# A hybrid decoder step: the prompt's compression, twelve cache pieces and paired key turns placed elsewhere

## The chip, the core and the metric

The kernel runs on one core of one Trainium2 chip. The metric is device microseconds for one launch of the whole program, the median of several runs. Of the core's engines, the text calls TensorE PE, VectorE DVE, ScalarE ACT, GpSimd POOL and SyncE SP, as the profile does. SP and POOL issue most of the DMAs, each on a queue of its own.

## What is computed

The reference is one inference step of a two-layer trunk (all float32), for a prompt of 256 tokens and for 8 sequences of 8 new tokens each with 2048 tokens of history. Layer one joins dilated attention (A) and a convolution module (B); layer two is sparse attention (C) with three branches. All tokens, 256 + 64 = 320, go through the projections together. What matters here:

```python
# A: three groups of 8 heads, head size 128
A_GROUPS = ((128, 1), (512, 4), (2048, 16))          # window, dilation
kidx = qidx[:, None] - steps[None, :]                # steps = 0, dil, 2 dil, ... win
s = einsum('bqhd,bqjhd->bqhj', q, k[kidx]) * scale + bias
# its caches come back shifted: full[:, full.shape[1] - keep:]
new_a = concatenate([a_hists[g], stack([k, v])], axis=1)[:, -keep:]

# C: compressed keys and values, for the prompt and for each sequence's history
ch = x.reshape(b, n_ch, 16, 2, 128)
blocks = concatenate([ch[:, :-1], ch[:, 1:]], axis=2) + pos     # 32 tokens each
h = silu(einsum('bnlgd,lde->bnge', blocks, w1) + b1)            # 32 taps
return einsum('bnge,ed->bngd', h, w2)
# compressed branch, the 16 best blocks of 64 it points at, and a window of 512
```

Most of the output bytes are the A caches of the 8 sequences, copied with a shift of 8 tokens from the old caches. The kernel cuts that copy into 176 DRAM-to-DRAM pieces of about 1 MB, which any stage can issue.

## The kernel before, in words

Five functions run one after another, each a block in which every engine has its own program and all engines meet at the end: `block_even_in` (first projection, bias tables, the convolution module), `block_attend_a` (dilated attention), `block_even_out_odd_in` (two projections), `block_attend_c` (sparse attention) and `block_final` (last projection and norm). I call them stage 1 to 5; `block_attend_c` is also the sparse stage.

**Projections.** A weight group is four quarters of 1 MB, loaded by SP in order; ACT rounds a quarter (L391), DVE makes the remainder (L447), and PE multiplies high and low parts with all 320 tokens (L329, L335). A counter, `proj.hi_used`, says which quarter PE is done with. Stage 1 has 26 such groups.

**Cache pieces.** `PIECES = [100, 60, 16]` (L159) says how many of the 176 pieces stages 1, 3 and 5 send. In stage 1 POOL sends them by `send(groups)` (L607 to L617): for every quarter of a named group it waits until PE has used that quarter and issues one piece. POOL's program there is one list in order: `send((1, 2, 3))`, two loads, `send((4, 5, 6))` (L624), a wait for the bias tables (`tab_done`), the 4 MB of pointwise weights (L626), eight small copies (L628), a wait for the stored tables, two copies that spread the tables into Toeplitz form in DRAM, 3 MB and 2 MB (L631, L632), `send((7,))` (L633), nine stores, `send(range(8, 21))` (L638). What stands behind a wait in this list waits with it, and all of its DMAs share POOL's queue.

**Dilated attention.** Keys arrive as rows (one tile holds 128 history tokens of one group, 8 heads), so PE must transpose ("turn") them before it can multiply. A quad is half a tile, four heads: `quad_turn` (L1161) does four transposes into one of two PSUM banks `kps`, ACT (even quads) or DVE (odd quads) copies the bank into one of two SBUF buffers `ktt` (`evac_k`, L1133 to L1141), and `quad_score` (L1173) multiplies (8 instructions in the profile's timeline where two quads run together). `scores` (L1183) turns quad q+1 ahead of the scores of quad q. There are 26 quads for each of 8 sequences. The 13 key tiles and the 13 value tiles of a sequence have one SBUF buffer each: SP reloads a key tile for the next sequence once PE has turned it (L1046), a value tile once PE has multiplied with it (L1052).

**Sparse attention.** For each sequence PE's `body(b)` takes 32 steps (`STEPS`): it works on attention of sequence b and meanwhile compresses the history of sequence b+1: it turns raw pages (`turn_raw`, L2393), does the taps (L2403) and the second product. `body(-1)`, with `attend=False`, only compresses sequence 0; ahead of it stand four raw turns, `turn_raw(0, j)`. The last, `body(NB - 1, make=False)`, has no sequence to compress. There, in steps 12 to 27, PE does the prompt's compression instead: 128 tap products (`prompt.taps`, L1985) four at a time per step, and in step 31 the second product (`prompt.second`, L1992). Among the same steps lies the end of the attention: after ACT's exps (L2367) the probabilities of the selected blocks are turned (L2445), copied out (L2320) and multiplied with the values (L2486), in five rounds, one buffer after another:

```python
VALUES_AT = {14: 0, 22: 1, 24: 2, 26: 3, 28: 4, 30: 5}
TURNS_AT = {**{n: n for n in range(TP)}, 12: TP, 20: TP + 1, 22: TP + 2, 24: TP + 3, 26: TP + 4, 28: TP + 5}
```

The prompt's tokens for this (`xkp`, 512 KB) are loaded by SP in `prompt.loads` (L1907), after the last raw pages; POOL permutes them (L1940).

**The prompt's heads.** After the last body PE runs `prompt.heads` (L1997): 16 head steps, software-pipelined over PE, ACT and DVE, counted by `pv_done`, which starts at 2. POOL's `rows` (L1942) waits for the first of them and then issues 54 DRAM-to-DRAM copies of new key and value rows (L1949, L1951), and waits for all to land before the stage can end.

The change touches `PIECES`, POOL's list in stage 1, `evac_k`, `quad_score` and `scores` in stage 2, `prompt_c` and `block_attend_c` in stage 4, and two numbers in `block_final`.

## Time and profile before

| | us |
|---|---|
| median of 3 runs | 2530.29 |
| lowest and highest | 2525.19, 2531.0 |
| the profiled execution | 2523.0 |
| its span | 2521.4 |
| stage 1, dilated attention, two projections, sparse stage, last stage (in the span) | 875, 349, 476, 670, 151 |
| PE busy in the span | 2309.8 (92%) |
| mean granted clock of PE | 0.951 |

The span is what the profiler recorded on the core; the execution's own time is 1.6 us longer. The profiled execution is 7.3 us below the median. Rows of the timeline give start and duration of a group of neighbouring instructions alike, the engine, the line in the kernel, the operation, output and inputs, their number, and in brackets how long the engine stood idle before and what it waited for. PEclk is the granted TensorE clock as a share of 2.4 GHz, and the DMA share is the mean busy share of the core's 16 DMA engines. A name with a q at its end (SPq, POOLq) is an engine's issue of DMAs.

### The profile page before, as it was taken

The numbers are of one execution on the slowest core, as the hardware profiler recorded it, in microseconds if no ns is written. First come the engines' busy times: TensorE is split into PE (matmuls) and PEld (weight loads), VectorE is DVE, ScalarE is ACT, GpSimd is POOL, SyncE is SP. The second block draws the span as 40 slices with busy tenths as digits, with TensorE's granted clock in tenths as the row PEclk, the third lists the DMA queues.
The fourth block names the chain that finished last, engine by engine and source line by source line (L and its number), as shares of the span: only waits on it lengthen the run. The fifth ranks groups of instructions, "written<-read, shape, count | busy, mean of one in ns | idle before, by whom it ended". The sixth has DMA issues, their size and how long they took to land. (4 is left out here: it accounts for less than half of the span.)

```text
span 2521.4 us, 49291 instructions
## 1 busy us (share of the span) xinstructions
PE 2309.8 (92%) x18768; PEld 2081.5 (83%) x18768; DVE 1272.8 (50%) x2337; ACT 732.4 (29%) x1061; POOL 343.4 (14%) x574
## 2 busy tenths in 40 slices
PE   8999899999999679999599999976999999988697
PEld 7999899999989647677599999975888888776597
DVE  4337589985547434344346347720333433437543
ACT  5222122223223122222233223211333333224333
POOL 1001100000000122221035010003000000112022
PEclk9999899999999879999799999997999999969799
DMA  8988989988779699999888999976655445613595
GB/s 278 311 300 285 378 302 318 318 300 300 242 271 334 214 376 365 393 397 352 305 311 292 329 330 368 320 260 167 212 194 180 167 167 166 211 40 102 182 345 202
DMA packets 248066, 686.17 MB, mean 272 GB/s; under 512 B 34010, under 2 KB 67330, under 8 KB 244848
## 3 DMA queue, kind: packets, MB, share of 16 engines
q1 hardware_dynamic: 195408, 396.67, 45.6%
q0 software_dynamic: 25920, 251.03, 27.9%
q10 hardware_dynamic: 26624, 36.91, 4.1%
q8 instruction: 78, 1.28, 0.2%
q14 instruction: 36, 0.29, 0.0%
HBM read 631.32 MB, written 250.80 MB: 350 GB/s over the span
## 5 line engine op out<-in xcount | busy, mean ns | idle before, releaser
L391 ACT CAST w_hi<-w 128x2048 fp32r<-128x2048 f32 x176 | 335.6, 1909 | 796.3 <-PE zb L329 233.8
L329 PE MATMUL zb<-xh,w_hi 128*128 128x320 f32 x1664 | 499.2, 313 | 15.9 <-ACT w_hi L391 13.4
L329 PE MATMUL zb<-xl,w_hi 128*128 128x320 f32 x1664 | 495.9, 311 | 0.0
L447 DVE TENSOR_TENSOR w_lo<-w,w_hi 128x2048 fp32r<-128x2048 f32 x180 | 418.3, 2327 | 143.7 <-ACT w_hi L391 131.4
L329 PEld LDWEIGHTS zb<-xh,w_hi 128*128 128x128 f32 x1664 | 317.8, 191 | 19.8 <-issue 10.3
L329 PEld LDWEIGHTS zb<-xl,w_hi 128*128 128x128 f32 x1664 | 316.8, 190 | 0.2
L335 PE MATMUL zb<-xh,w_lo 128*128 128x320 f32 x1664 | 260.9, 308 | 0.0
L2403 PE MATMUL spc<-xtc,cmp_w 128*128 128x254 f32 x1024 | 252.2, 383 | 0.7 <-ACT xtc L2331 0.7
L335 PEld LDWEIGHTS zb<-xh,w_lo 128*128 128x128 f32 x1664 | 248.3, 187 | 0.2 <-DVE w_lo L447 0.2
L329 PE MATMUL zc<-xh,w_hi 128*128 128x320 f32 x704 | 207.9, 310 | 2.0 <-DVE xT L456 1.4
L329 PE MATMUL zc<-xl,w_hi 128*128 128x320 f32 x704 | 207.2, 309 | 0.0
L2403 PEld LDWEIGHTS spc<-xtc,cmp_w 128*128 128x128 f32 x1024 | 182.5, 192 | 22.1 <-issue 3.8
L1170 PE MATMUL kps<-ident,ka 128*128 128x128 f32 x832 | 138.2, 292 | 15.2 <-DMA ka<-in_cache_a_kv 15.2
L2331 ACT COPY xtc<-spc 128x512 f32<-128x512 f32 x128 | 75.0, 586 | 249.3 <-PE spc L2393 249.3
L1141 DVE COPY ktt<-kps 128x512 f32<-128x512 f32 x104 | 71.9, 691 | 145.2 <-PE kps L1170 145.2
L616 POOL DMA_DIRECT2D out<-in_cache_a_kv x100 | 49.0, 490 | 688.3 <-PE zb L329 688.3
L1170 PEld LDWEIGHTS kps<-ident,ka 128*128 128x128 f32 x832 | 91.4, 144 | 56.0 <-issue 39.8
L329 PEld LDWEIGHTS zc<-xh,w_hi 128*128 128x128 f32 x704 | 132.1, 188 | 2.8 <-issue 2.7
L329 PEld LDWEIGHTS zc<-xl,w_hi 128*128 128x128 f32 x704 | 132.1, 188 | 0.1
L461 DVE TENSOR_TENSOR z<-zb,rx 128x320 f32<-128x320 f32 x104 | 50.0, 492 | 146.5 <-PE zb L335 141.0
L335 PE MATMUL zc<-xh,w_lo 128*128 128x320 f32 x704 | 111.9, 312 | 3.3 <-DVE w_lo L447 3.3
L1141 ACT COPY ktt<-kps 128x512 f32<-128x512 f32 x104 | 61.0, 586 | 181.0 <-PE kps L1170 181.0
(432 smaller groups left out, 3496.7 us busy)
## 6 DMA issues: line engine op xcount, KB each, us to landing
out<-in_cache_a_kv POOLq DMA_DIRECT2D x144, 960.0 KB, 6.7
w<-in_w_in_even SPq DMA_DIRECT2D x104, 1024.0 KB, 8.0
ka<-in_cache_a_kv SPq DMA_DIRECT2D x24, 2048.0 KB, 19.2
va<-in_cache_a_kv SPq DMA_DIRECT2D x24, 2048.0 KB, 23.2
w<-in_w_in_odd SPq DMA_DIRECT2D x44, 1024.0 KB, 8.2
sel<-in_cache_c_kv SPq DMA_DIRECT2D x128, 256.0 KB, 5.4
out<-in_cache_a_kv POOLq DMA_DIRECT2D x32, 1008.0 KB, 6.7
raw<-in_cache_c_kv SPq DMA_DIRECT2D x120, 256.0 KB, 4.1
```

Source lines behind the costliest of these rows:

```text
L329: ins = pe.matmul(self.banks[c][:, 0:T], self.hi[:, q % 2, j, c * P:(c + 1) * P], x[:, q * self.kq + j, :], start=(q == 0 and j == 0 and m ...
L335: ins = pe.matmul(self.banks[c][:, 0:T], self.lo[:, q, j, c * P:(c + 1) * P], self.xh[:, q * self.kq + j, :], start=False, stop=(q == self ...
L391: act.copy(self.hi[:, q % 2, :, :], self.wt[:, q % 4, :, :]).then_inc(self.hi_ready, 1)
L447: dve.tensor_tensor(self.lo[:, q, :, :], self.wt[:, q, :, :], self.hi[:, q % 2, :, :], ALU.subtract).then_inc(self.lo_ready, 1)
L461: dve.tensor_tensor(self.z[:, c, :], self.banks[c][:, 0:T], self.scale, ALU.mult).then_inc(self.z_ready, 1)
L616: pool.dma_start(*pieces[sent + n]).then_inc(copied, 16)
L1141: copy(ktt[:, q % 2, :], kps[q % 2][:, :]).then_inc(sem, 1)
L1170: ins = pe.transpose(kps[q % 2][:, j * P:(j + 1) * P], kt[g][:, r, h * HD:(h + 1) * HD], k.ident[:, :])
L2331: act.copy(xt[:, 2 * kv:2 * kv + 2, :, chunks:chunks + 2 * n].rearrange("p g l (u n) -> p u (g l) n", n=n), xr[:, :].rearrange("p (u c n) ...
L2403: ins = pe.matmul(hb[i][:, 0:CG * NCS], cmp.w1[:, i, l, :], xt[:, 2 * i:2 * i + 2, l % CS, l // CS:l // CS + NCS], start=(l == 0), stop=(l ...
```

## The change

- Stage 1 sends 88 pieces rather than 100: none for the quarters of groups 5, 6 and 7. So `send((7,))` is gone from behind the Toeplitz copies, and the pointwise weights come behind group 4's pieces.
- The twelve pieces go to the sparse stage: `rows` issues one after each of the first twelve head steps and only then the 54 row copies; it waits for all to land.
- Dilated keys: `ktt` has four buffers, quads q+2 and q+3 are turned ahead of the scores of q and q+1, and a copy into a buffer waits for the scores of quad q−4 rather than q−2. The PSUM banks stay two.
- The prompt's compression moves from the last body to the beginning of the sparse stage. Its tokens are SP's first load there; DVE permutes them as its first work; PE does 16 tap records ahead of each of the four raw turns; ACT's two exps stand before the first exp of sequence 0; DVE finishes ahead of `keys(0)`; the second product is in step 28 of `body(-1)`; DVE copies the results right after `keys(0)`; and PE waits for them before `body(0)`. The tokens lie in SBUF where later the scores `s` lie, and the products in other PSUM banks.
- The last body has no prompt work left, and the heads no longer wait for it.

```diff
@@ -156,7 +156,7 @@
...
-PIECES = [100, 60, 16]
+PIECES = [88, 60, 12, 16]
@@ -621,7 +621,7 @@
...
-                sent += send((4, 5, 6))
+                sent += send((4,))
                 pool.wait_ge(tab_done, len(rounds))
@@ -630,7 +630,6 @@
...
                 pool.dma_start(k.toe_c, dram_ap(k.tab_c, P - 1, [(FW, CH), (-1, P), (1, NP)])).then_inc(toe_stored, 16)
-                sent += send((7,))
                 pool.wait_ge(c_evac, 4)
@@ -992,7 +991,7 @@
...
-        ktt = k.sb("ktt", [P, 2, 4 * P])
+        ktt = k.sb("ktt", [P, 4, 4 * P])
@@ -1137,8 +1136,8 @@
...
                     eng.wait_ge(turned, b * NQUAD + (q + 1))
-                    wait(eng, score_tiles, b * NQUAD + (q - 1))
-                    copy(ktt[:, q % 2, :], kps[q % 2][:, :]).then_inc(sem, 1)
+                    wait(eng, score_tiles, b * NQUAD + (q - 3))
+                    copy(ktt[:, q % 4, :], kps[q % 2][:, :]).then_inc(sem, 1)
@@ -1177,18 +1176,21 @@
...
-                        ins = pe.matmul(sps[column_tile(h), g * P:(g + 1) * P], qz[:, z_block(g, r, h)], ktt[:, q % 2, j * P:(j + 1) * P],
+                        ins = pe.matmul(sps[column_tile(h), g * P:(g + 1) * P], qz[:, z_block(g, r, h)], ktt[:, q % 4, j * P:(j + 1) * P],
...
                 def scores(b, head=True):
                     quad_turn(b, 0)
+                    quad_turn(b, 1)
                     pe.wait_ge(qz_ready, b * 7 + 7)
                     wait(pe, max_done, b * 1)
-                    for q in range(NQUAD):
-                        if q + 1 < NQUAD:
-                            quad_turn(b, q + 1)
+                    for q in range(0, NQUAD, 2):
+                        for ahead in (q + 2, q + 3):
+                            if ahead < NQUAD:
+                                quad_turn(b, ahead)
                         quad_score(b, q)
+                        quad_score(b, q + 1)
                         if q == 8 and head:
                             head_values(b - 1)
@@ -1744,7 +1746,7 @@
...
-                pieces = stage_pieces(k, 2)
+                pieces = stage_pieces(k, 3)
@@ -1864,16 +1866,16 @@
...
-    hidden = (sps[0][:, 0:512], sps[0][:, 512:1024])
-    second_k, second_v = sps[1][:, 0:P], sps[1][:, P:P + CKV]
+    hidden = (sps[1][:, 512:1024], tps[0])
+    second_k, second_v = tps[1][:, 0:P], tps[1][:, P:P + CKV]
@@ -1902,9 +1904,13 @@
...
+    copied = k.sem("copied_p")
+
+    def tokens(sp):
+        sp.dma_start(xk[:, :, :], k.z2[C_KC:C_KC + 2 * CKV, 0:NP].rearrange("(c p) t -> p c t", p=P)).then_inc(in_, 16)
+
     def loads(sp):
         sp.wait_ge(raw_free[0], raw_free[1])
-        sp.dma_start(xk[:, :, :], k.z2[C_KC:C_KC + 2 * CKV, 0:NP].rearrange("(c p) t -> p c t", p=P)).then_inc(in_, 16)
@@ -1934,13 +1940,11 @@
...
-        pool.wait_ge(xt_free[0], xt_free[1])
-        pool.wait_ge(in_, 16)
-        for c in range(4):
-            pool.tensor_copy(xp[:, c, :, :], xk[:, c, :].rearrange("p (n l) -> p l n", l=CS)).then_inc(xp_ready, 1)
 
     def rows(pool):
-        pool.wait_ge(pv_done, 3)
+        for n, piece in enumerate(stage_pieces(k, 2)):
+            pool.wait_ge(pv_done, 3 + n)
+            pool.dma_start(*piece).then_inc(copied, 16)
@@ -1952,6 +1956,7 @@
...
         pool.wait_ge(rows_out, 16 * n_rows)
+        pool.wait_ge(copied, 16 * PIECES[2])
@@ -1998,7 +2003,6 @@
...
             pe.wait_ge(sem, value)
-        pe.wait_ge(kc_ready, 2)
         pe.wait_ge(kv_in, 64)
@@ -2046,6 +2050,11 @@
...
+    def permute(dve):
+        dve.wait_ge(in_, 16)
+        for c in range(4):
+            dve.tensor_copy(xp[:, c, :, :], xk[:, c, :].rearrange("p (n l) -> p l n", l=CS)).then_inc(xp_ready, 1)
...
-    def dve(dve):
+    def keep(dve):
         dve.wait_ge(w2_done, 1)
         dve.tensor_copy(kc[:, :], second_k[:, 0:CG * NCP]).then_inc(kc_ready, 1)
         dve.tensor_copy(vc[:, :], second_v[0:NCP, :]).then_inc(kc_ready, 1)
+
+    def dve(dve):
         dve.wait_ge(gates_in, 32)
@@ -2123,20 +2134,19 @@
...
-        xk = k.sb("xkp", [P, 4, NP])
...
+        k.sb("raw_rest", [P, 4 * NP])
...
-        xp = k.sb("xpp", [P, 4, CS, NP // CS])
...
-        s = k.sb("s_sc", [P, NSC])
+        with nc.sbuf_tensor("s_sc", [P, NSC], F32) as s:
+            pass
+        xk = k.sb("xkp", [P, 4, NP])
+        xp = k.sb("xpp", [P, 4, CS, NP // CS])
+        k.sb("s_rest", [P, NSC - 8 * NP])
@@ -2244,6 +2258,7 @@
...
+                prompt.tokens(sp)
                 load_first(sp, 0)
@@ -2345,6 +2360,8 @@
...
                             if not attend:
                                 act.wait_ge(cmp.ready, 2)
+                                for i in range(2):
+                                    prompt.hidden_exp(act, i)
                             hidden_exp(b + 1, 0)
@@ -2367,9 +2384,6 @@
...
-                        if not make and n in (13, 15):
-                            prompt.hidden_exp(act, (n - 13) // 2)
@@ -2538,10 +2552,8 @@
...
-                        elif 12 <= n < 28:
-                            prompt.taps(pe, (n - 12) // 8, (n - 12) % 8 * 4, 4)
-                        elif n == 31:
-                            prompt.second(pe)
+                            if not attend and n == 28:
+                                prompt.second(pe)
@@ -2557,9 +2569,11 @@
...
                 for j in range(NRK):
+                    prompt.taps(pe, j // 4, j % 4 * 8, 8)
                     turn_raw(0, j)
                 body(-1, attend=False)
                 pe.wait_ge(small_in, 128)
+                pe.wait_ge(prompt.compressed, 2)
                 body(0, first=True)
@@ -2660,11 +2674,7 @@
...
-                    else:
-                        prompt.hidden_dve(dve, 0)
                     ev(15)
-                    if not make:
-                        prompt.hidden_dve(dve, 1)
@@ -2677,10 +2687,14 @@
...
+                prompt.permute(dve)
                 cmp.dve(dve, ob)
                 dve.wait_ge(small_in, 128)
                 dve.tensor_scalar(qs[:, :, :], qs[:, :, :], SCALE, None, ALU.mult).then_inc(scaled, 1)
+                for i in range(2):
+                    prompt.hidden_dve(dve, i)
                 keys(0)
+                prompt.keep(dve)
```

## Rows read from the trace of the kernel before

**Rows 1.** Busy us (instructions) per engine, granted clock, DMA share, GB/s: the sparse stage.

```profile
1700.00:2370.00 670.00, 611.02 (x4444) 498.97 (x4444) 274.46 (x900) 198.03 (x530) 65.98 (x143) 0.92 0.49 155
```

**Rows 2.** The same columns, two stretches of the first stage.

```profile
245.00:283.00 38.00, 38.00 (x264) 37.69 (x263) 27.44 (x53) 7.64 (x4) 9.73 (x18) 1.00 1.03 384
283.00:330.00 47.00, 34.59 (x195) 33.64 (x194) 26.24 (x60) 9.51 (x5) 2.17 (x5) 0.82 0.95 352
```

**Rows 3.** Waits in 283 to 330: us in total, times, longest.

```profile
ACT w_hi L391 <- DMA w<-in_w_in_even: 43.0, 5, 14.3
```

**Rows 4.** DMA issues in 240 to 300: line, count, KB each, median us to landing.

```profile
w<-in_w_in_even SPq DMA_DIRECT2D x8, 1024.0 KB, 23.2
```

**Rows 5.** The page's DMA issues, whole run, same columns.

```profile
out<-in_cache_a_kv POOLq DMA_DIRECT2D x144, 960.0 KB, 6.7
w<-in_w_in_even SPq DMA_DIRECT2D x104, 1024.0 KB, 8.0
```

**Rows 6.** Windows of the second stage, columns as in rows 1.

```profile
1005.00:1165.00 160.00, 156.68 (x2743) 114.25 (x2734) 66.18 (x173) 46.83 (x93) 38.82 (x69) 1.00 1.03 395
1185.00:1195.00 10.00, 9.56 (x285) 8.57 (x288) 5.19 (x18) 2.94 (x7) 0.00 (x0) 1.00 0.45 146
```

**Rows 7.** Timeline of PE, end of the sparse stage's last pass.

```profile
2200.19 1.87 PE L1985 MATMUL spc<-xpp,cmp_w 128*128 128x30 f32 x16
...
2215.26 3.46 PE L1985 MATMUL spc<-xpp,cmp_w 128*128 128x30 f32 x16
2218.65 1.97 PE L2486 MATMUL ob<-sel,pttc 128*64 128x128 f32 x16
2220.56 1.11 PE L2445 MATMUL xsb<-ident,s_sc 128*128 128x128 f32 x4
...
2239.02 0.64 PE L2484 MATMUL ob<-vnc,pttc 8*64 8x128 f32 x4
```

**Rows 8.** Timeline of ACT there: the first exp of the selected branch.

```profile
2204.66 0.72 ACT L2367 ACTIVATE s_sc<-s_sc,st_sc 128x512 f32<-128x512 f32 x1 [3.69 <-DVEq L2655]
```

**Rows 9.** Timeline of DVE there: a copy out of PSUM.

```profile
2215.51 0.69 DVE L2320 COPY pttc<-xsb 128x512 f32<-128x512 f32 x1 [10.94 <-PE xsb L2445]
```

**Rows 10.** Window of that end, columns as in rows 1.

```profile
2200.00:2240.00 40.00, 39.50 (x236) 36.72 (x234) 7.85 (x22) 5.17 (x13) 0.00 (x0) 0.53 0.00 1
```

**Rows 11.** Waits of PE in 1707 to 1737, columns as in rows 3.

```profile
PE spc L2393 <- DMA raw<-in_cache_c_kv: 18.0, 4, 6.0
```

**Rows 12.** Timeline of POOL (start, us, line, operation, idle before), first stage.

```profile
238.81 0.49 POOL L616 DMA_DIRECT2D out<-in_cache_a_kv  x1 [6.55 <-PE zb L329]
239.29 0.93 POOL L626 DMA_DIRECT2D wide<-in_conv_pw_w  x1
```

**Rows 13.** Timeline of PE, second stage.

```profile
898.46 1.11 PE L1170 MATMUL kps<-ident,ka 128*128 128x128 f32 x4
...
973.57 1.04 PE L1170 MATMUL kps<-ident,ka 128*128 128x128 f32 x8
...
975.26 0.65 PE L1170 MATMUL kps<-ident,ka 128*128 128x128 f32 x4
...
976.18 0.66 PE L1170 MATMUL kps<-ident,ka 128*128 128x128 f32 x4
```

**Rows 14.** Timeline of SP, second stage: key loads of two sequences, three apart.

```profile
1019.41 17.80 SPq L1046 DMA_DIRECT2D ka<-in_cache_a_kv  x4
...
1137.65 12.05 SPq L1046 DMA_DIRECT2D ka<-in_cache_a_kv  x4
```

**Rows 15.** Window of the sparse stage's beginning, columns as in rows 1.

```profile
1700.00:1740.00 40.00, 17.73 (x172) 12.21 (x173) 0.42 (x1) 4.90 (x9) 19.70 (x40) 0.59 0.74 157
```

**Rows 16.** Window of the first twelve head steps, columns as in rows 1.

```profile
2259.00:2338.00 79.00, 63.55 (x406) 51.73 (x404) 61.31 (x321) 34.04 (x155) 27.78 (x54) 0.96 0.36 105
```

**Rows 17.** Timeline of PE: the prompt's twelfth head step ends.

```profile
2336.46 1.16 PE L2024 MATMUL ob<-ptpc,vvp 128*128 128x128 f32 x8
```

**Rows 18.** Timeline of SP: the last stage's first issue.

```profile
2370.17 0.36 SPq L1733 DMA_DIRECT2D gcol<-in_final_norm  x1
```

More of the change, by code:

```diff
@@ L1771, in _ @@
                 pool.wait_ge(y_last, 16)
-                pool.wait_ge(copied, 16 * PIECES[2])
+                pool.wait_ge(copied, 16 * PIECES[3])
             @block.scalar
@@ L1864, with prompt_c @@
 NSC = O_C + NCS
-Prompt = namedtuple("Prompt", "loads tables stores queries rows hidden_exp act taps second heads hidden_dve dve")
-def prompt_c(k, cmp, tiles, sps, tps, ops, raw_free, xt_free, banks_free):
+Prompt = namedtuple("Prompt", "tokens loads tables stores queries rows hidden_exp act taps second heads compressed permute hidden_dve keep dve")
+def prompt_c(k, cmp, tiles, sps, tps, ops, raw_free, banks_free):
     q_all, xk, kk, v, tab, q, xp, sc, cmask, gr, hh, he, kc, vc, pt, pc, st = tiles
     ot = q_all
-    hidden = (sps[0][:, 0:512], sps[0][:, 512:1024])
-    second_k, second_v = sps[1][:, 0:P], sps[1][:, P:P + CKV]
+    hidden = (sps[1][:, 512:1024], tps[0])
+    second_k, second_v = tps[1][:, 0:P], tps[1][:, P:P + CKV]
     xp_ready, in_, kv_in, gates_in, rows_out = k.sem("pc_xp_ready"), k.sem("pc_in"), k.sem("pc_kv_in"), k.sem("pc_gates_in"), k.sem("rows_a_out")
@@ L2111, in dve @@
         steps(dve, step)
-    return Prompt(loads, tables, stores, queries, rows, hidden_exp, act, taps, second, heads, hidden_dve, dve)
+    return Prompt(tokens, loads, tables, stores, queries, rows, hidden_exp, act, taps, second, heads, kc_ready, permute, hidden_dve, keep, dve)
 def block_attend_c(nc, k):
@@ L2138, in block_attend_c @@
         pc_p = k.sb("pcpc", [NCP, CG, 2, P])
-        k.sb("xt_rest", [P, 4 * PAST - 4 * NP - CG * (2 * 3 * NP + 6 * P + 2 * P)])
+        k.sb("xt_rest", [P, 4 * PAST - CG * (2 * 3 * NP + 6 * P + 2 * P)])
         qs = k.sb("qsc", [P, CH, NS])
@@ L2200, in block_attend_c @@
                                    pt_p, pc_p, k.sb("stpc", [P, CG, 2, 4, 3])),
-                          sps, (scb, xs, mb), ob, (raw_turned, NB * NR), (h_done, 2 * NB), ((s_evac, 5 * NB), (o_ready, NB)))
+                          sps, (scb, xs, mb), ob, (raw_turned, NB * NR), ((s_evac, 5 * NB), (o_ready, NB)))
         def page_of(eng, b, pg):
```

## The prediction

> **What bounds the kernel now.** I read the stages first, then each place that the diff touches. By count TensorE bounds it; in the sparse stage, for one, it is busy 611 of 670 us with the DMAs at 0.49 [rows 1]. But the places that the diff touches have other limits. In the first stage there is a hole: between 283 and 330 us TensorE is busy 34.59 of 47 us at a granted clock of 0.82, where the 38 us before are solid at 1.00 [rows 2]. ScalarE's wait for the weight loads ends last there, 43.0 us in five waits, the longest 14.3 [rows 3], since a 1 MB weight load takes 23.2 us to land around that time [rows 4] against 8.0 over the whole run [rows 5]; the DMA share stands at 1.03 and 0.95 [rows 2]. So that hole is the DMAs'. The second stage looks like TensorE's (156.68 of 160 us busy) and is as much the DMAs': share 1.03 at 395 GB/s [rows 6]. At the end of the sparse stage's last pass TensorE does the prompt's taps between two steps of a serial chain, at half clock [rows 7 to 10], and at that stage's beginning it stands idle for raw pages [rows 11].
>
> **Part A, cache pieces out of stage 1.** At full clock the 34.59 busy us at 0.82 are 28.4 us of work, so 47 − 28.4 = 18.6 us are lost in that stretch [rows 2]. What fills the queue there is POOL's: 4 MB of pointwise weights at 239.29, right behind a piece at 238.81 and with no wait of their own [rows 12], then 5 MB of Toeplitz tables, with pieces of 960 KB around them, one per quarter of a weight group (6.55 + 0.49 = 7.04 us [rows 12]). The change takes twelve of these pieces away: eight ahead of the pointwise weights, so that they and the tables can go out up to 8 x 7.04 = 56 us earlier, and four behind them. The 9 MB then compete with the weight stream alone (1.05 MB per 7.04 us, 149 GB/s). At the 384 GB/s moved in 245 to 283 [rows 2], 235 GB/s are left, and 9.4 MB are through in 40 us, before the pieces of group 8 come. The 38 us from 245 show that such a stretch of full DMA costs TensorE nothing while its buffers last (38.00 of 38.00 busy [rows 2]). I take 16 of the 18.6 us back and leave 2.6 for the burst: **−16**, bounds −18.6 and 0 (the burst only moves).
>
> **Part B, turns in pairs.** One quad period is 976.18 − 975.26 = 0.92 us, a turn 0.65 of it, so that its scores add 0.27; two turns together take 1.04 [rows 13]. A pair of quads is then some 1.04 + 2 x 0.27 = 1.58 instead of 1.84: 0.26 for each of 13 pairs in 8 sequences, 27 us if TensorE were the bound. But the loads of the keys start every (1137.65 − 1019.41)/3 = 39.4 us [rows 14] with the DMAs at 1.03 [rows 6]; at 395 GB/s that is 15.6 MB per sequence, and none of it goes away. A faster TensorE waits for keys. What can be won is where the DMAs have room: 1185 to 1195, share 0.45 [rows 6], where loads wait for TensorE to free the tiles: 10 x 0.55 = 5.5 us. **−5**, nearest to that row; bounds −27 and +2 (the second turn ahead of each sequence's first score, 1.04 − 0.65 = 0.4 us, in some of the sequences).
>
> **Part C, the last pass.** Removed: 128 tap records on the path. Sixteen take 1.87 us at full clock and 3.46 at half [rows 7]. Without them, what is left from the first exp's end at 2204.66 + 0.72 = 2205.4 [rows 8] is serial: turn 1.11, copy out 0.69 [rows 9], values 1.97 [rows 7], then the next turn. Four such steps are 15.1 us and a short last one some 2.2 (a turn of half size, a copy, one set of values), so the values end at 2222.7 instead of 2239.66 (2239.02 + 0.64 [rows 7]): −17.0. At full clock turn and values halve: 4 x 2.23 + 1.4 = 10.3, end 2215.7, −24. The clock was 0.53 there with TensorE busy 39.50 of 40 us [rows 10]; with gaps between the steps I see no reason for it to rise. The Trainium skill, "TensorE: Matmul & The Clock Gate", section "HAM oscillation — how this bites in real kernels", says that TensorE waits between bursts of matmuls bring the clock down; by it the taken-out taps, which fill the gaps today, would cost clock, and the end is the −17.0 one, not −24. The copies of the compressed keys and values before the first prompt head go too, some 0.5. **−17.5**, bounds −14 (0.8 us more of handover per step) and −24.
>
> **Part C, the front.** Added: the same 128 taps, 8 x 1.87 = 15 us at full clock or 27.7 at half, ahead of the raw turns; a second product and two exps. The cover is TensorE's idle time there, 18.0 us in four waits for raw pages [rows 11], in steps of up to 6.0. Only the last eighth lies behind the last raw pages (+1.9), and the second product with its exps adds 1.5. The prompt's tokens, 0.52 MB, now go first on SP's queue: at the 157 GB/s of this stretch [rows 15] every raw page comes 3.3 us later, TensorE's wait with it. Against that, TensorE is busy 17.73 us at 0.59 there [rows 15]; with taps in the gaps the clock may rise sooner, which I price at −3.5 (about half of 17.73 x 0.41 = 7.3). The permutation moves to VectorE, busy 0.42 of 40 us there [rows 15], and is hidden by the wait for raw pages; uncovered it is at most 2.8 (four copies, each of half the elements of the 0.69 us one [rows 9]). The new wait of TensorE before the first body, behind which all of that sequence's attention is queued, I price at nothing: the second product stands in step 28 of 32, and the taps of the last steps cover VectorE's two copies; without that cover they are the 0.5 from above. 3.3 + 1.9 + 1.5 − 3.5: **+3**, bounds 0 and +11 (half clock throughout: 27.7 − 18.0, and the second product).
>
> **Part C, POOL.** Twelve pieces, one per head step, are hidden beneath the heads (DMA share 0.36 there [rows 16]). But the 54 row copies, 27.78 us of POOL's issue [rows 16], now wait for the twelfth of 16 steps, which ends at 2336.46 + 1.16 = 2337.6 [rows 17]; with the piece's own issue (0.5) and 6.7 to land [rows 5] POOL ends at 2372.6. The next stage's first issue by SP stands at 2370.17 [rows 18]: **+2.5**, bounds 0 and +5 (a piece still ahead of the last rows for part of its 6.7).
>
> **Sum.** −16 − 5 − 17.5 + 3 + 2.5 = −33. The profiled execution is 2523.0 us, its span 2521.4, and 7.3 below the median of the runs, 2530.3. So 2490 on the profiled execution's scale, and 2530.3 − 33 = **2497 us** as a median.
>
> **Rivals.**
> 1. *The stall stays in stage 1.* Speaks for it: the weights and tables alone are 9.4 MB on the queue that also held the pieces, and weight loads took 23.2 us to land beside it [rows 4]. Against: the first 38 us of such a stretch cost nothing [rows 2]. The Trainium skill, "DMA: Bandwidth & Descriptors", section "Queues, rings and completion order", says that each DMA engine goes in turns between the queues that have work, packet by packet; by it a weight load is slowed whenever POOL's queue holds anything, however little. The burst would cost then what it costs now, but for the four pieces behind it: 3.9 of the 16.5 MB that 47 us at 352 GB/s move [rows 2], so 18.6 x 3.9/16.5 = 4.4 us. Part A would be −4, the sum −21: 2509 us.
> 2. *The front and the end cost more.* Taps at half clock between raw turns (+11 rather than +3) and rows late behind the pieces (+5): the sum −22.5, 2508 us. For it: the clock of 0.59 [rows 15].
> 3. *Slower: pairs drain the K tiles and the clock falls.* In the second stage TensorE would catch up with the loads in each sequence and wait within it, and turn at half clock afterwards: a turn of four is 1.11 at 898.46, right after a wait for keys, against 0.66 [rows 13], so a quad costs about 1.6 for 0.92. At +0.67 each, 50 of the 208 quads eat the other parts' 33 us; all would be +139, from which the 33 go. With half the quads so, +70 − 33: 2567 us. Against: the loads set the pace already, so time lost to the clock is at first only the waiting.
>
> **How the numbers follow.** My forecast 0.62, rival 1 0.17, rival 2 0.15, rival 3 0.06. The range: the bounds put the forecast's own case between about −46 (24 us for the last pass, 15 for the second stage, the rest as taken) and −22; rivals 1 and 2 reach to −21, and some of both to −17: 2484 to 2513. 0.3% is 7.6 us, about what a measurement of this kernel can tell from no change. Of rival 3 two thirds end slower by more than that; rivals 1 and 2 together come near no change. Faster 0.91, same 0.05, slower 0.04.
>
> **What would show it.** Right: the stretch of stage 1 around 283 to 330 with TensorE solid at 1.00 and weight loads landing in about 8 us; stage 2 shorter by 5 at an unchanged 395 GB/s, with TensorE idle for keys; the last pass's values ending some 17 us earlier after the exps, at half clock, with no taps; no tap set waiting at the front except for its tokens, raw waits shorter by 15. Wrong: weight loads still landing in 20 us once the pointwise weights are out; turns of 1.1 us in the middle of the second stage; a second stage shorter by 20 or more, which would mean that the loads were not its bound; POOL's rows as the last thing in the sparse stage by more than 5 us.

## The result and the profile after

The changed kernel takes 2509.76 us in the median of five runs (2507.77 to 2510.94) beside 2530.29 for the kernel before (2521.89 to 2533.6): the ratio is 0.9934, with a 95% interval of 0.9913 to 0.9955. It is faster, by about 0.7%, or half of the 1.3% that I forecast; the time itself lies inside the range. The profiled execution is 2507.77 us, its span 2506.1 against 2521.4, so 15.3 us are to be found where the sum said 33. (The medians lie 20.5 us apart: the profiled execution before was 7.3 us below its median, the one after 2.0.)

Stage for stage, from the first instruction of one to the first of the next (us):

| | stage 1 | dilated attention | two projections | sparse stage | last stage |
|---|---|---|---|---|---|
| before | 875.6 | 348.7 | 476.2 | 669.7 | 151.2 |
| after | 858.1 | 345.4 | 476.5 | 675.5 | 150.6 |
| difference | −17.5 | −3.3 | +0.3 | +5.8 | −0.6 |
| forecast | −16 | −5 | 0 | −12 | 0 |

Stage 1 and the dilated attention did nearly what the sum said. The sparse stage got longer instead of shorter, and the whole miss is in it. I cut it at five marks: its first instruction, the first tap of a history (L2403 before, L2417 after), the first exp of the selected branch in the last pass, the first product of the prompt's heads, the end of the last one, and the next stage's first issue.

| | front | middle | tail of the last pass | heads | end |
|---|---|---|---|---|---|
| before | 36.3 | 467.8 | 38.2 | 122.6 | 4.7 |
| after | 45.4 | 468.1 | 20.9 | 120.7 | 20.3 |
| difference | +9.1 | +0.3 | −17.3 | −1.9 | +15.6 |
| forecast | +3 | 0 | −17.5 | 0 | +2.5 |

**What went right.** Windows of the kernel after, columns as in rows 1 (busy us of TensorE, its weight loads, VectorE, ScalarE and GpSimd, then clock, DMA share, GB/s): the weights' burst and the hole of stage 1, the middle of the dilated attention, the front and the tail of the sparse stage.

```profile
205.00:245.00 40.00, 38.33 (x242) 35.82 (x242) 29.06 (x35) 8.54 (x7) 7.49 (x11) 0.91 0.94 333
283.00:330.00 47.00, 47.00 (x323) 47.00 (x322) 40.74 (x94) 11.51 (x6) 3.42 (x7) 1.00 0.91 317
985.00:1145.00 160.00, 145.10 (x2680) 120.87 (x2670) 65.30 (x169) 45.63 (x90) 38.79 (x69) 0.96 1.03 392
1694.00:1725.00 31.00, 30.24 (x144) 29.84 (x144) 0.00 (x0) 4.36 (x8) 6.12 (x12) 0.50 0.62 129
2194.00:2212.00 18.00, 13.76 (x90) 9.97 (x90) 2.42 (x7) 3.61 (x10) 0.00 (x0) 0.50 0.00 0
```

Where [rows 2] had 34.59 us of TensorE at 0.82, all 47 are busy at 1.00. The pointwise weights go out at 207.75 and the tables at 216.43, 32 us earlier than in [rows 12] and not 56, since the bias tables are ready only then; no piece is behind them until 277.63 (timeline of POOL, after, then the weight loads among the DMA issues in 207 to 250):

```profile
207.75 0.93 POOL L626 DMA_DIRECT2D wide<-in_conv_pw_w  x1 [38.66 <-PE rb L778]
...
216.43 1.65 POOL L631 DMA_DIRECT2D toe_a<-tab_a  x1 [3.89 <-DMA tab_hw<-y]
...
277.63 0.53 POOL L616 DMA_DIRECT2D out<-in_cache_a_kv  x1 [19.99 <-PE zb L329]
```

```profile
w<-in_w_in_even SPq DMA_DIRECT2D x5, 1024.0 KB, 16.4
```

Beside this burst a weight load takes 16.4 us to land, twice the usual [rows 5], and TensorE waits for none of them: in 207 to 283 its only wait is 1.4 us for ScalarE.

In the dilated attention TensorE is now busy 145.10 of 160 us where it was 156.68, and the DMAs move 392 GB/s at a share of 1.03 as before [rows 6]: TensorE became faster and waits. In the waits of TensorE over the stage, its wait for key loads is 34.6 us in eight (before: 15.2 in three):

```profile
PE kps L1169 <- DMA ka<-in_cache_a_kv: 34.6, 8, 6.7
```

The tail is the serial chain of the prediction, at half clock throughout (timeline of TensorE, after). First turn, values, next turn, and the last values; nothing stands between them but the copies:

```profile
2194.45 1.09 PE L2459 MATMUL xsb<-ident,s_sc 128*128 128x128 f32 x4 [4.40 <-ACT s_sc L2384]
2196.32 1.98 PE L2500 MATMUL ob<-sel,pttc 128*64 128x128 f32 x16 [0.78 <-DVE pttc L2335]
2198.23 1.12 PE L2459 MATMUL xsb<-ident,s_sc 128*128 128x128 f32 x4
...
2211.00 0.64 PE L2498 MATMUL ob<-vnc,pttc 8*64 8x128 f32 x4
```

**What went wrong.** The front: there are eight raw turns, not the four I wrote ahead of the prediction, each behind 16 tap records (64 products, which the profile records as 128). The first set takes 1.97 us. Then TensorE waits 6.40 us for the first raw page, and from 1694.47 to 1724.7 a turn, a set, a turn, a set follow without a wait, each of these seven sets 3.46 us (timeline of TensorE, after). The granted clock is 0.50 over these 31 us, though TensorE is busy for 30.24 of them (window above).

```profile
1686.10 1.97 PE L1990 MATMUL spc<-xpp,cmp_w 128*128 128x30 f32 x16
1694.47 1.12 PE L2407 MATMUL spc<-ident,raw 128*128 128x128 f32 x4 [6.40 <-DMA raw<-in_cache_c_kv]
1695.38 3.46 PE L1990 MATMUL spc<-xpp,cmp_w 128*128 128x30 f32 x16
1698.65 1.09 PE L2407 MATMUL spc<-ident,raw 128*128 128x128 f32 x4
1699.54 3.46 PE L1990 MATMUL spc<-xpp,cmp_w 128*128 128x30 f32 x16
...
1725.38 2.06 PE L2417 MATMUL spc<-xtc,cmp_w 128*128 128x254 f32 x4 [0.68 <-ACT xtc L2346]
```

The end: the last product of the heads, POOL's twelfth piece and its last eight row copies, the DRAIN at the end of POOL's block (the rows by line give count, shortest, median and longest ns, and the first and last start), and the next stage's first issue.

```profile
2333.09 2.08 PE L2028 MATMUL ob<-ptpc,vvp 128*128 128x128 f32 x8
```

```profile
2307.44 0.49 POOL L1947 DMA_DIRECT2D out<-in_cache_a_kv  x1 [6.70 <-PE ob L2028]
...
2331.51 4.01 POOL L1955 DMA_DIRECT2D out<-kv  x8
```

```profile
L2229 POOLq DRAIN  x1: 10267/10267/10267, 2343.9 to 2343.9; - x1
...
L2229 SPq DRAIN  x1: 13/13/13, 2344.2 to 2344.2; - x1
```

```profile
2355.43 0.36 SPq L1735 DMA_DIRECT2D gcol<-in_final_norm  x1
```

TensorE is through at 2335.2, SP at 2344.2. POOL's rows have landed at 2343.8, and then its DRAIN takes 10.27 us to 2354.2, with all other engines waiting at the barrier. Without it the stage would still have ended late: SP is through 9.0 us behind the last product, 3.4 in the kernel before (2368.9 for 2365.5), since its last store takes 8.0 us to land beside POOL's rows, there 2.4. In the kernel before, the DRAIN took 9.29 us, at 2293.3, beneath 70 us of heads:

```profile
L2215 POOLq DRAIN  x1: 9287/9287/9287, 2293.3 to 2293.3; - x1
```

### The profile page after: what moved, and what is told of

The parts are those of the page before. It is cut to its first block and busy times, and to the rows that moved or that the text cites. A ratio compares the mean times of both kernels' runs of the same rounds, so it can differ in the third digit from the quotient of the medians.

```text
span 2506.1 us, 49268 instructions
## 1 busy us (share of the span) xinstructions
PE 2283.6 (91%) x18768; PEld 2093.2 (84%) x18768; DVE 1274.9 (51%) x2341; ACT 732.9 (29%) x1061; POOL 340.9 (14%) x570
## 5 line engine op out<-in xcount | busy, mean ns | idle before, releaser
L2417 PE MATMUL spc<-xtc,cmp_w 128*128 128x254 f32 x1024 | 253.2, 384 | 0.7 <-ACT xtc L2346 0.7
L2417 PEld LDWEIGHTS spc<-xtc,cmp_w 128*128 128x128 f32 x1024 | 182.8, 192 | 22.6 <-issue 4.2
L1169 PE MATMUL kps<-ident,ka 128*128 128x128 f32 x832 | 122.5, 294 | 35.6 <-DMA ka<-in_cache_a_kv 34.6
L1169 PEld LDWEIGHTS kps<-ident,ka 128*128 128x128 f32 x832 | 97.5, 150 | 57.4 <-issue 44.4
L616 POOL DMA_DIRECT2D out<-in_cache_a_kv x88 | 43.2, 491 | 601.2 <-PE zb L329 601.2
```

What stands on the lines that cost most here:

```text
L616: pool.dma_start(*pieces[sent + n]).then_inc(copied, 16)
L1169: ins = pe.transpose(kps[q % 2][:, j * P:(j + 1) * P], kt[g][:, r, h * HD:(h + 1) * HD], k.ident[:, :])
L2417: ins = pe.matmul(hb[i][:, 0:CG * NCS], cmp.w1[:, i, l, :], xt[:, 2 * i:2 * i + 2, l % CS, l // CS:l // CS + NCS], start=(l == 0), stop=(l ...
```

## The experiments

My theory: the miss is two terms of the sparse stage, POOL's end (rows behind the last piece, their landing, then the DRAIN) and the taps at half clock in the front. Rivals: the pieces slow the heads or the rows by contention; the tokens' load makes the front longer; part A or B isn't worth what the two profiles make it seem. The same cuts for all kernels (us; one profiled execution each):

| kernel | span | stage 1 | dilated | sparse | front | middle | tail | heads | end |
|---|---|---|---|---|---|---|---|---|---|
| before | 2521.4 | 875.6 | 348.7 | 669.7 | 36.3 | 467.8 | 38.2 | 122.6 | 4.7 |
| after | 2506.1 | 858.1 | 345.4 | 675.5 | 45.4 | 468.1 | 20.9 | 120.7 | 20.3 |
| pieces_only | 2513.5 | 857.4 | 349.9 | 677.8 | 36.0 | 466.2 | 32.7 | 122.3 | 20.6 |
| front_and_pairs | 2511.5 | 877.0 | 346.5 | 659.2 | 44.8 | 467.7 | 20.9 | 121.1 | 4.7 |
| rows_first | 2505.5 | 858.7 | 345.6 | 673.6 | 45.7 | 467.8 | 20.9 | 134.6 | 4.7 |
| rows_merged | 2504.3 | 858.2 | 349.1 | 669.0 | 45.1 | 468.0 | 20.9 | 120.9 | 14.2 |
| no_taps | 2498.4 | 859.5 | 343.6 | 668.5 | 38.5 | 468.1 | 20.9 | 120.8 | 20.1 |
| v_slim_single | 2512.9 | 881.4 | 338.0 | 662.0 | 36.5 | 466.0 | 32.5 | 122.4 | 4.7 |
| v_slim_pairs | 2495.0 | 880.7 | 315.0 | 668.0 | 36.8 | 467.5 | 39.5 | 119.5 | 4.7 |
| rows_early | 2497.0 | 859.3 | 346.9 | 662.3 | 45.8 | 468.8 | 18.0 | 125.1 | 4.7 |
| seven_only | 2499.9 | 866.9 | 347.8 | 656.9 | 45.8 | 467.6 | 20.9 | 117.9 | 4.7 |
| taps_in_body | 2497.9 | 857.9 | 349.4 | 663.3 | 37.2 | 481.0 | 19.4 | 121.0 | 4.7 |
| end_early | 2480.6 | 847.3 | 345.5 | 660.3 | 45.3 | 468.8 | 20.9 | 120.6 | 4.7 |

One execution says little about a few us: stage 1 spreads from 857.4 to 859.5 over the seven kernels with the change's pieces there, and the dilated attention from 343.6 to 349.4 over the nine with pairs and all loads.

### The parts by themselves

Part A alone, on the kernel before (pieces_only): its edit is the `PIECES`, `send` and `rows` hunks of the diff.

> The kernel before with part A alone: twelve pieces from stage 1 to the heads, pieces ahead of the rows as in the change. Theory: stage 1 shorter by 17.5 us as in the changed kernel (the hole at 283 to 330 is gone), and the sparse stage longer by 15 to 16 at its end (rows, landing, DRAIN), so the span is 2521.4 - 17.5 + 15.5 = about 2519.5. Rival (pieces out of stage 1 are worth what they seem, and the loss at the end belongs to part C's earlier heads): the sparse stage is longer by less than 5, span about 2507.

Stage 1 fell to 857.4 and the end rose to 20.6, so POOL's end comes with part A, not with part C. The rival fell: +15.9 at the end is far from under 5, and the whole stage is 8.1 longer. The span is 6 under my number since the tail, in which nothing was changed, took 32.7 instead of 38.2: the prompt's taps run at half clock through most of it in both, but here the clock was back before the end (0.81 in its last 9 us). The four profiles with taps in the tail have 38.2, 32.7, 32.5 and 39.5; the nine without have 18.0 to 20.9. Over ten runs the ratio to before is 0.9968 (0.9946 to 0.9990).

Parts B and C without A (front_and_pairs): the same hunks undone on the changed kernel.

> The changed kernel without part A: all 100 pieces in stage 1, and the 54 rows after the first head step as before. Theory: stage 1 has its hole again, 874 to 875 us; the second stage 346; in the sparse stage the front is 46 and the end 3.9 as in the kernel before, the tail after the exps 21, so the stage is about 660 against 669.6: span about 2510, the part of the gain that is not part A's. Rival (the loss at the stage's end comes with part C, whose heads start earlier than POOL's work): an end of 15 or more after the last head step, stage at 670 or more.

As the theory has it, but for stage 1, 2 us above it: front 44.8, tail 20.9, end 4.7, sparse stage 659.2. Ratio 0.9963 (0.9942 to 0.9984) over ten runs. So each half of the change gave about a third of a per cent, and the two add up to the whole.

### POOL's end

The rows ahead of the pieces (rows_first):

```diff
     def rows(pool):
-        for n, piece in enumerate(stage_pieces(k, 2)):
-            pool.wait_ge(pv_done, 3 + n)
-            pool.dma_start(*piece).then_inc(copied, 16)
+        pool.wait_ge(pv_done, 3)
         n_rows = 0
...
+        for n, piece in enumerate(stage_pieces(k, 2)):
+            pool.wait_ge(pv_done, 3 + n)
+            pool.dma_start(*piece).then_inc(copied, 16)
         pool.wait_ge(rows_out, 16 * n_rows)
```

> The changed kernel with POOL's list in the sparse stage turned round: the 54 row copies after the first head step, then the twelve pieces, one for each head step from where the rows are through. Theory (POOL's end): in the changed kernel the sparse stage ends 20.3 us after the last head step (2335.2 to 2355.4), against 4.7 before, because the rows wait for the twelfth piece, land at 2343.8, and only then comes the 10.3 us DRAIN at the end of POOL's block, which before lay hidden at 2293. With the rows first, POOL's last issue is the twelfth piece at about 2308, its landing about 2314, the DRAIN over by 2325, ahead of the last head step: the stage ends 4.7 us after the heads again and the span falls by 15 to 16 us to about 2490.5. Rival (the pieces slow the heads' own transfers, or the rows' landing, by contention): the same bytes move in the same stretch, so the span stays within 4 us of 2506.

The end came back to 4.7 as the theory said, and the span did as the rival said: the heads took 13.9 us more. Both have a place in the trace. The head steps' counter had run ahead while POOL issued the rows, so five pieces left at once, and behind them on the DMAs' side stands the next step's table for the prompt's heads. VectorE waits 10.8 us for it, most of the 13.9, and the head steps stop (timeline of POOL, then the waits in 2266 to 2296, rows_first):

```profile
2259.40 2.44 POOL L1958 DMA_DIRECT2D out<-in_cache_a_kv  x5
2266.18 0.49 POOL L1958 DMA_DIRECT2D out<-in_cache_a_kv  x1 [4.34 <-PE ob L2029]
```

```profile
DVE scp L2115 <- DMA tpc<-toe_c: 10.8, 1, 10.8
```

The DRAIN is as long as after, 10.27 us, but begins at 2327.3 and is over before the heads are:

```profile
L2230 POOLq DRAIN  x1: 10267/10267/10267, 2327.3 to 2327.3; - x1
```

Six runs have a median of 2507.07, not to be told from the change.

The pieces first, and the 48 small row copies made six (rows_merged):

```diff
-                for b in range(NB):
-                    pool.dma_start(k.out_a_s[g][b, w - NQ:w, kv, :, :].rearrange("t h d -> t (h d)"),
-                                   k.kv[NP + b * NQ:NP + (b + 1) * NQ, c:c + NH * HD]).then_inc(rows_out, 16)
-                n_rows += 1 + NB
+                pool.dma_start(k.out_a_s[g][:, w - NQ:w, kv, :, :].rearrange("b t h d -> b t (h d)"),
+                               k.kv[NP:NP + NB * NQ, c:c + NH * HD].rearrange("(b t) n -> b t n", b=NB)).then_inc(rows_out, 16)
+                n_rows += 2
```

> The changed kernel, pieces first as there, but the eight row copies of the eight sequences made one DMA for each group and kind: 12 row DMAs instead of 54. POOL's issue of the rows falls from 27.6 us (54 at 0.51) to about 7 to 10. Theory (POOL's end): the rows land some 18 to 20 us earlier, at about 2325, and the DRAIN lies before the last head step or ends right behind it at 2335 to 2336; the stage end comes back by 14 to 16 us, span about 2491. It also tells what the DRAIN's length goes with: if with the number of DMAs of the block (125 falls to 83), 10.3 falls to about 7; if with what the DMAs hold (rows and bytes are the same), it stays at 10. Rival (contention): span within 4 us of 2506.

The issue did shrink, to 7 us, and the end got only 6.1 us shorter. I had taken the rows' landing for a matter of issue. With everything issued by 2318.5 they still land at 2345.0, at a DMA share of 1.04 and 1.06 (windows, then the rows by line, rows_merged): the rows are 6.5 MB, SP's stores of the heads' outputs run beside them, and at this point the DMAs are the limit. Against the last product, at 2339.1 here, the DRAIN begins 6.1 us behind it, 8.7 in the change; that is 2.6 of the 6.1, and the shorter DRAIN is the rest.

```profile
2320.00:2330.00 10.00, 7.29 (x44) 5.83 (x44) 8.24 (x42) 4.61 (x21) 0.00 (x0) 0.94 1.04 330
2330.00:2340.00 10.00, 8.58 (x34) 6.94 (x32) 1.54 (x3) 0.73 (x2) 0.00 (x0) 0.50 1.06 274
```

```profile
L2228 POOLq DRAIN  x1: 6837/6837/6837, 2345.1 to 2345.1; - x1
```

The DRAIN fell by 3.43 us for 42 DMAs fewer: 81.7 ns each. The twelve pieces more had made it 0.98 us longer (9.287 to 10.267): 81.7 ns each again. So what it takes goes with the number of DMAs that POOL issued, not with their bytes, in this place. It isn't simply their number in the block: end_early, below, issues 129 and has 7.7 us, with pieces well ahead of the rest.

The rows ahead of the heads (rows_early): as rows_first, but POOL starts the rows when the last pass's scores are copied out (`pool.wait_ge(*banks_free[0])` in place of `pool.wait_ge(pv_done, 3)`).

> The changed kernel with the 54 row copies ahead of the heads: POOL starts them when the last pass's scores are copied out (about 2188), in a stretch where the DMAs move 26 GB/s, and then sends the twelve pieces, one for each of the first twelve head steps as in the change. Theory (POOL's end, with the burst as a second cost): rows first gave the 15.6 us at the end back but put five pieces and 54 rows into two head steps and cost the heads 13.9. With the rows spread ahead of the heads no five pieces come at once: rows landed by about 2225, heads 120 to 123 us as in before and in the changed kernel, DRAIN over at about 2325, stage end 3.9 us after the last head step. Sparse stage 659 to 661 against 675.3, span 2490 to 2492. Rival (the pieces themselves hold the heads up, whatever the order): heads 130 or more, span 2500 or more.

```profile
2194.98 0.52 POOL L1951 DMA_DIRECT2D out<-kv  x1 [41.16 <-DVE s_sc L2616]
...
2218.14 3.99 POOL L1953 DMA_DIRECT2D out<-kv  x8
2235.84 0.51 POOL L1958 DMA_DIRECT2D out<-in_cache_a_kv  x1 [13.72 <-PE ob L2029]
```

```profile
L2230 POOLq DRAIN  x1: 10267/10267/10267, 2322.8 to 2322.8; - x1
...
L2230 SPq DRAIN  x1: 13/13/13, 2344.0 to 2344.0; - x1
```

Rows and pieces no longer meet. The end is 4.7, the heads 125.1 (4.4 more than after, less than the rival's 130; the clock is 0.68 in their first 38 us where the changed kernel has 0.80), the sparse stage 662.3. The 4.4 don't come with the order: the three kernels below that share it have heads of 117.9 to 121.0. Six runs: median 2495.24, ratio to before 0.9871 (0.9839 to 0.9903). That is the gain I had forecast for the change, but not by my sum, since the front still costs its 9.4 us.

### The front

The changed kernel without 62 of the 64 tap products (no_taps):

```diff
-        for l in range(lo, lo + n):
+        for l in range(lo + n - 1, lo + n) if lo + n == CB else ():
             ins = pe.matmul(hidden[i][:, 0:CG * NCP], cmp.w1[:, i, l, :],
-                            xp[...], start=(l == 0), stop=(l == CB - 1))
+                            xp[...], start=True, stop=True)
```

> The changed kernel with 62 of the prompt's 64 tap products left out (two remain, which hand on the counters); the prompt's compressed keys and values are therefore not computed. All loads, waits and the second product stay. Theory (taps at half clock): the front of the sparse stage is 9.0 to 9.7 us longer than before since eight sets of 3.46 us at 1.2 GHz, each with a raw turn of 1.09, follow one another without any wait from 1694.5 to 1724.7; what the tokens' load costs by itself is 3.5 (first raw turn 14.5 us after the stage's beginning, 11.0 before). Without the taps the first regular tap comes 39.5 to 40 us after the stage's beginning rather than 45.4 (36.3 before), so the span falls by 5 to 6. Rival (the front is longer because the tokens push all raw pages back): the first regular tap stays at 44 or later, span within 2 us of 2506.

The front is 38.5, one us less than expected, and TensorE waits for raw pages again, 20.2 us in four:

```profile
PE spc L2407 <- DMA raw<-in_cache_c_kv: 20.2, 4, 8.3
```

So of the 9.1 us, 6.9 are the taps, and 2.1 are left for the tokens' load (with two taps left in). The rival that gave all to the tokens fell.

The taps among sequence 0's own instead (taps_in_body, on rows_early):

```diff
                 for j in range(NRK):
-                    prompt.taps(pe, j // 4, j % 4 * 8, 8)
                     turn_raw(0, j)
...
+                            if not attend and n < 16:
+                                prompt.taps(pe, n // 8, n % 8 * 4, 4)
```

> The kernel with the rows early, and the prompt's taps not between the raw turns of the front but four products at a time in steps 0 to 15 of the first pass, among the taps of sequence 0. Theory (at the front the taps run at 1.2 GHz, 3.46 us a set, which the raw waits cover in part): without them the first regular tap stands at 38.5 to 39.5 us after the stage's beginning instead of 46.5; among the regular taps they run at 2.4 GHz, 1.87 us a set, with nothing to cover them: 15 us. The stage is 7 to 8 us longer than with the rows early, span about 2504. Rival (taps of this shape run at half clock wherever they stand, as in the last pass of before): 27.7 us among the regular taps, which lose clock too, and the stage 20 or more longer. Other rival (they find cover in the first pass): stage as long or shorter.

The clock is the theory's: 0.50 in the front, 0.99 where the taps stand among the others (windows, taps_in_body).

```profile
1699.00:1722.00 23.00, 9.69 (x34) 6.49 (x35) 0.00 (x0) 4.69 (x8) 5.02 (x10) 0.50 0.75 164
1724.00:1756.00 32.00, 32.00 (x229) 30.06 (x228) 2.49 (x10) 5.53 (x11) 0.56 (x3) 0.99 0.39 114
```

Front and middle together are 518.2 against 514.6, 3.6 longer, not 7 to 8, since the middle grew by 12.1 rather than 15, and the front fell to 37.2. By these two executions, one of each kernel, the place the change chose for the taps is the better of the two all the same, at half clock and all: some 20 us of waits lie beneath them (no_taps).

### Part B and part A

The value loads of sequences 2 to 8 cut to an eighth, with single turns and with pairs (v_slim_single, v_slim_pairs):

```diff
-                        sp.dma_start(vt[g][:, lo:hi, :], tile_src(g, lo, hi, b, 1)).then_inc(v_in[n], 16)
+                        if first:
+                            sp.dma_start(vt[g][:, lo:hi, :], tile_src(g, lo, hi, b, 1)).then_inc(v_in[n], 16)
+                        else:
+                            sp.dma_start(vt[g][:, lo:hi, 0:HD], tile_src(g, lo, hi, b, 1)[:, :, 0:HD]).then_inc(v_in[n], 16)
```

> The kernel before with the value loads of sequences 2 to 8 in the dilated attention cut to one head of eight (128 of 1024 columns); the other heads are multiplied with the first sequence's values. Some 5.7 MB of 15.6 per sequence are not loaded, nothing else changes. Theory (the second stage is bound by TensorE and by the loads at nearly the same pace): TensorE's own pace of 37.3 us per sequence becomes the bound, against 39.4 of the loads; the second stage falls from 349 by 10 to 20 us. Rival (TensorE alone bounds it): 349 within 4.

> The same cut of the value loads, with the change's turns in pairs (and nothing else of the change). Theory (pairs save TensorE's time, which the loads then hide): the second stage is 20 to 27 us shorter than with single turns and the same cut, where with all loads it is 3.4 shorter (mean of four runs with pairs 346.1, of two without 349.5). Rival (turning in pairs saves TensorE nothing, whatever the loads): within 5 us of the single turns with the same cut.

```profile
1005.00:1165.00 160.00, 156.55 (x2824) 114.87 (x2817) 66.68 (x174) 46.24 (x91) 40.27 (x76) 1.00 0.73 255
```

```profile
1005.00:1165.00 160.00, 158.42 (x2988) 132.28 (x2978) 73.82 (x187) 51.62 (x100) 43.05 (x73) 1.00 0.76 261
```

With the loads cut, the DMAs stand at 0.73 and 0.76 and pairs are worth 338.0 − 315.0 = 23.0 us; with all loads they were worth 3.3. Pairs do save most of the 27 us that the prediction gave as a bound, and the loads hide it. Single turns by themselves gained only 10.7 from the cut: there TensorE is close behind.

Group 7's four pieces alone out of stage 1 (seven_only, on rows_early): `PIECES = [96, 60, 4, 16]` and `send((4, 5, 6))`.

> The kernel with the rows early, but groups 5 and 6 send their eight pieces in stage 1 again; only group 7's four, behind the Toeplitz copies, are gone to the heads. Theory (the hole in stage 1 is a backlog on POOL's queue, and the pieces ahead of the pointwise weights and the tables push these 30 us back into the following groups' pieces): the tables start at 245 again, and more than half of the 18.6 us hole is there: stage 1 at 866 or more against 857 to 858.6. Rival (the hole goes with the bytes behind the tables, so that four of them take all of it away): stage 1 within 3 us of 858. By my prediction's first rival, which shared the hole out by bytes, four pieces would take 4.4 us of 18.6 away: 870 to 872.

```profile
283.00:330.00 47.00, 41.31 (x265) 40.81 (x264) 38.53 (x90) 13.08 (x7) 2.94 (x6) 0.93 0.94 346
```

At full clock 41.31 us at 0.93 are 38.4, so 8.6 of the 18.6 us are still lost, and 10.0 are gone. Stage 1, 866.9, is above the theory's 866, but the part of the hole that is left is 46%, not more than half. Four pieces took away more than the 4.4 that sharing by bytes gave them, and less than all. Pieces ahead of the weights and tables do push (the tables start at 247.05 again), and so do those behind.

The last group of stage 1 without pieces (end_early, on rows_early): `PIECES = [84, 60, 16, 16]`, `send((24,))`, and four pieces one after another at the beginning of the last pass, ahead of the rows.

> The kernel with the rows early, and the last group of stage 1 sends no pieces; its four go out one after another at the beginning of the last pass of the sparse stage, before the rows. Theory (POOL's DRAIN sets the end of stage 1 too): with the rows early POOL's last piece in stage 1 landed at 849.6, the DRAIN ran from 849.8 to 858.1, and SP, the last of the others, was through at 852.5. Without group 25's pieces POOL is through at its gate store some 25 us earlier, the DRAIN is over before 852.5, and stage 1 ends 5 to 6 us earlier: stage 1 at 852 to 853.5, span about 2491. Rival (what ends stage 1 is the last stores, and POOL's DRAIN lies beside them): stage 1 within 2 us of 858. Four more pieces in the last pass can cost there: up to 4 us where they hold the last page loads up.

```profile
L570 POOLq DRAIN  x1: 8323/8323/8323, 849.8 to 849.8; - x1
...
L570 SPq DRAIN  x1: 7/7/7, 852.6 to 852.6; - x1
```

```profile
L570 POOLq DRAIN  x1: 7997/7997/7997, 837.6 to 837.6; - x1
...
L570 SPq DRAIN  x1: 7/7/7, 846.1 to 846.1; - x1
```

Stage 1 fell by 12.0, not by 5 to 6. The DRAIN went off the path (837.6 + 8.0 = 845.6, ahead of SP's end at 846.1), and SP's end itself came 6.5 us earlier, 846.1 for 852.6. Of these, 2.1 are an earlier end of TensorE; for the rest the last store that SP waits for lands 2.9 us after its issue, not 7.2, with no piece and no gate store still under way beside it. Nothing was paid in the last pass: middle 468.8 as in rows_early. The kernel before had the same end of stage 1, a DRAIN from 865.1 to 874.4 with SP through at 867.9. Five runs: 2484.96, ratio to before 0.9827 (0.9811 to 0.9844), the fastest version here.

## Why the prediction was wrong

- **Part A**, −16: −17.5 measured, and within 2 of it in pieces_only and rows_early. Its rival, with the queue taken in turns, had the burst cost the same again. The hole is gone, 47.00 of 47 us busy, and where the burst now lies, 205 to 245, TensorE waits for no weights. The weights and tables went out 32 us earlier and not the 56 of the sum, which sufficed. The rule of the Trainium skill beside that rival ("DMA: Bandwidth & Descriptors", "Queues, rings and completion order") agrees with the trace as far as it goes: with POOL's queue full a weight load takes 16.4 us for 8.0. What decided, as I read it, is how long that lasts against what the buffers hold.
- **Part B**, −5: −3.3 measured, −2.7 by the mean of the nine kernels with pairs (346.6) and the two without (348.7, 349.9), less than the nine differ among themselves. The reason holds (v_slim pair: 23.0 with room on the DMAs). The rival of falling clock didn't come: 0.96 in the middle of the stage.
- **The last pass**, −17.5: −17.3 measured, at half clock: the window says 0.50. The section of the Trainium skill named there, "HAM oscillation — how this bites in real kernels", agrees with the fall: the clock is 1.00 in 2150 to 2185 and 0.50 from 2194 on, and between them TensorE waits 4.40 us for the exps. That the gaps of the chain then hold the clock down, as I had it, is not shown: in rows_early the same chain, with the same gaps of 0.68 to 0.78 us, has its last two sets of values in 1.09 us instead of 1.98, and the tail is 18.0. One execution flattered the term, since the tail before swings between 32.5 and 39.5.
- **The front**, +3: +9.1 measured. The step that failed is "with taps in the gaps the clock may rise sooner, which I price at −3.5", and with it the taps at 1.87 us a set, of which the idle time was to cover all but the last set (+1.9). Across the 6.40 us wait the clock fell to 1.2 GHz, and it stayed there while TensorE did taps and turns for 30 us with hardly a gap; here gaps, of which that section of the Trainium skill speaks, weren't what held it there. So the sets took 1.97 + 7 x 3.46 = 26.2 us and not 15, more than the idle time there. [rows 10] had shown it: 0.53 with TensorE busy 39.50 of 40 us, the same taps among its work. The bound with half clock throughout, +11, was nearer; the taps' cost is 6.9 us (no_taps). Why the clock stayed down is open.
- **POOL's end**, +2.5 with a bound of +5: +15.6 measured. The step that failed is "with the piece's own issue (0.5) and 6.7 to land [rows 5] POOL ends at 2372.6". The landing was nearly right: 36.6 us after the twelfth step (2307.15 to 2343.8) for 35.0. But POOL doesn't end there. The DRAIN of 10.27 us was missing from the sum, and so from the bound, and with it the 1.2 us from its end to the next stage's first issue. It stood in the trace of before, 9.29 us at 2293.3, under cover. What I say of POOL's list, that what stands behind a wait waits with it, holds for the end of the block too.

The two misses are 6.1 + 13.1 = 19.2 us, and the smaller ones (−1.9 in the heads, −1.5 in part A, +1.7 in part B) take them to 17.5 of the 17.7 between −33 and −15.3.

That the median, 2509.76, stands beside the 2509 of rival 1 is chance: its reason, the stall that stays in stage 1, did not come. Rival 2 (2508) named the right two places, with 5 us for POOL's end where 15.6 were lost. The lower end of the range rests on a wrong sum besides: −16 − 15 − 24 + 3 + 2.5 is −49.5, not −46.

## What to carry to other kernels

When an engine's last work in a stage is moved later, look at what its block does after the last instruction that you wrote: here a DRAIN that grew by 82 ns with each DMA, harmless beneath 70 us of heads, was worth 10 us once POOL ended last, and it was the end of stage 1 all along. Bulk copies go where the DMAs are idle and nobody waits for a small load behind them, and a counter that paces them paces nothing once it has run ahead. An engine's saving beside a resource that is full is worth what that resource has spare: measure it by cutting the other's load.

## What I had not expected of the hardware

- The DRAIN at the end of POOL's block: 10.27 us for 125 DMAs in the sparse stage, 6.84 with 42 fewer, 9.29 with 12 fewer, and in stage 1 8.32 with 131, 8.98 with 139 and 8.00 with 127: 82 ns for each DMA more or less. On SP the same instruction took 7 to 13 ns. Why 129 DMAs took only 7.7 us in end_early, and stage 1's 131 less than the sparse stage's 125, is open.
- TensorE's clock at 1.2 GHz through 30 us in which it was busy for 30.24 of 31 (front, after), and at 2.4 GHz with the same taps among sequence 0's own (0.99 in 1724 to 1756, taps_in_body).
